# A second issuer for the weight loads of a decoder layer on eight cores

## The chip, the cores and the metric

The kernel runs on the 8 cores of one Trainium2 chip. The cores exchange nothing. The time is that of the slowest core in microseconds (us) of device time; lower is better. PE is TensorE, ACT is ScalarE, DVE is VectorE, POOL is GpSimd and SP is SyncE.

## What is computed

One inference step of one decoder layer, for a prompt of 256 tokens and for 8 sequences with 8 new tokens each, in float32, with shared weights (D = 2048, D_FF = 5632):

```python
mod = silu(cond) @ w_ada + b_ada                    # six vectors of 2048
u = x * (1 + sc1) + sh1
proj = u @ w_in                                     # q,k,v,f; retention q,k,v,g; gates ga,gb
oa = forgetting_attention(...); ob = groupnorm(retention(...)) * silu(gr)
merged = sigmoid(ga) * (oa @ w_pa) + sigmoid(gb) * (ob @ w_pb)
x = LN(ALPHA * x + g1 * (merged @ w_o))
a, bv = split((x * (1 + sc2) + sh2) @ w_up)
x = LN(ALPHA * x + g2 * ((gelu(causal_dwconv3(a)) * bv) @ w_down))
```

Each core does 32 prompt tokens and one of the 8 sequences, and the keys and values of all 256 prompt tokens. So each core reads all the weights: 365 MB of the 374 MB that it moves.

## The kernel before

**Weights as a stream.** The host lays all weights out as 696 chunks of 512 KB (128 partitions x 1024 float32) in the order of use. On the chip they go through a ring of buffers `raw`: 13 slots up to chunk 372, and four more from then on, in the space of x, once the last head's `attend` is done. `LEAVES[n]` (L206) is the chunk whose buffer chunk n takes over: n - 13, and n - 17 from chunk 373 (`GROWN`) on. Each slot has a semaphore `landed`; one semaphore `used` counts the chunks that PE is done with.

**Who loads.** SyncE issues every load in the order of use (L480 to L501). Load n waits for `used` to reach `LEAVES[n] + 1`. The four loads of the new slots wait for `attend` of the last head instead. Between the weights SyncE issues x (2.1 MB, behind load 15) and the rest of the constants (1.5 MB, behind load 33). GpSimd's own queue loads the small inputs, and the pages of the cache by indirect DMA.

**The order of all work.** `schedule()` writes one list, `SCHEDULE`, and all engines but SyncE walk it in order. An entry `("chunk", n, kind, index, c)` is PE's matmuls on chunk n; n is called a position here. Other entries come between them: `rows_of` (ScalarE copies a finished bank of 512 columns out), `turn` and `use` (PE transposes it, ScalarE or VectorE take it), `tile` (ScalarE copies k or v of a head), and the six jobs of each attention head. A chunk of kind ka, va, kr or vr (64 of the 696, one in four or five between chunks 40 and 335) is a *tile chunk*: it is split in a high part `w_hi` by ScalarE and a low part `w_lo` by VectorE, and PE does 24 matmuls on it, against four on any other. The split of chunk m stands at position m - 4: on ScalarE's list the entry of chunk n holds the splits of the chunks up to n + 4. A split waits for the chunk's landing, and ScalarE stays in it until then.

**What ScalarE does besides.** The Exp of c at the very start, all `rows_of` copies, the copies of each head, the high parts of u (`u_hi`, L719, one for each of the modulation's blocks 4 to 7), Gelu and the roots of the norms.

The stages, by chunk: up to about chunk 90 the modulation (ada) and head 0's keys and values; up to 359 the seven other heads with the rest of ada, the queries and gates between them; from 360 (`MERGE0`) on the products pa and pb, w_o, then w_up and w_down in turns.

Of the kernel before, what the change touches and what calls it, by code (L numbers as in the profile page):

```python
# [39 lines left out]
H = 8  # L40
# [17 lines left out]
RAW = 13  # L58
MORE = 4
# [134 lines left out]
CHUNKS = sum(u[3] for u in UNITS)  # L194
MERGE0 = next(e[1] for e in SCHEDULE if e[0] == "chunk" and e[2] == "pa")

GROWN = MERGE0 + RAW
SLOT = [n % RAW if n < GROWN else (RAW + n - GROWN if n < GROWN + MORE else None) for n in range(CHUNKS)]
# [5 lines left out]
SPLIT_CHUNKS = [n for n in range(CHUNKS) if not WHOLE[n]]  # L204
SPLIT_NO = {n: k for k, n in enumerate(SPLIT_CHUNKS)}
LEAVES = [n - RAW if n < GROWN else n - RAW - MORE for n in range(CHUNKS)]  # L206

AHEAD = [min(CHUNKS, n + 1 + (LEAD if n < MERGE0 else LATE_LEAD)) for n in range(CHUNKS)]
AHEAD = [max(AHEAD[0:n + 1]) for n in range(CHUNKS)]
# [34 lines left out]
def build(nc, a):  # L244
# [3 lines left out]
    def place(name, shape, dt=F32, offset=None):  # L248
        size = -(-int(np.prod(shape[1:])) * 4 // 32) * 32
        if offset is None:  # L250
            offset = top[0]
            top[0] += size
        assert offset + size <= limit, (name, offset, size, limit)
        return nc.alloc_sbuf_tensor_at(name, shape, dt, offset=offset)
# [12 lines left out]
    raw = [place(f"raw{s}", [P, CW]) for s in range(RAW)]  # L267
# [96 lines left out]
    def c_(name, rows=P, first=0, n=None):  # L364
        at, width = (CONST if name in CONST else FEW)[name]
        return (consts if name in CONST else few)[0:rows, at + first:at + first + (width if n is None else n)]
# [14 lines left out]
    with ctx:  # L381
# [6 lines left out]
        def sem(name):  # L388
            return ctx.enter_context(nc.semaphore(name))

        landed = [sem(f"landed{s}") for s in range(RAW + MORE)]
# [61 lines left out]
        def is_b_taken(eng, job, h):  # L453
            eng.wait_ge(b_taken, B_NO[job, h] + 1)
# [11 lines left out]
        def chunk_used(eng, n):  # L466
            eng.wait_ge(used, n + 1)
# [9 lines left out]
        last_tile_chunk = max(last_chunk["vr", H - 1], max(last_chunk[k, 3] for k in ("ga", "gb")))  # L477
        block = ctx.enter_context(nc.Block())

        @block.sync  # L480
        def _(sp):
            def load(n):

                if GROWN <= n < GROWN + MORE:
                    is_b_taken(sp, "attend", H - 1)
                elif n >= RAW:
                    chunk_used(sp, LEAVES[n])
                sp.dma_start(raw[SLOT[n]][:], a["w"][n, :, :]).then_inc(landed[SLOT[n]], 16)  # L488

            sp.dma_start(c_raw[:], a["c"]).then_inc(c_in, 16)  # L490
            for n in range(RAW):
                load(n)
                if n == 0:
                    sp.dma_start(c_("ident"), a["consts"][:, 0:P]).then_inc(ident_in, 16)
            for n in range(RAW, CHUNKS):
                load(n)
                if n == RAW + 2:
                    sp.dma_start(x[:], a["x"]).then_inc(x_in, 16)
                if n == RAW + 20:
                    sp.dma_start(consts[:, P:], a["consts"][:, P:]).then_inc(consts_in, 16)  # L500
                    sp.dma_start(few[:], a["few"]).then_inc(few_in, 16)  # L501

            sp.wait_ge(conv_kept, 2 * NFF)
            sp.dma_start(a["conv"], conv_out[:]).then_inc(out_done, 16)
            for s, made in ((Y_DVE, y_made), (Y_POOL, y_made_2)):
                sp.wait_ge(made, 1)
                sp.dma_start(a["y"][:, s, :], r[:, s, :]).then_inc(out_done, 16)
            for q in range(2):
                sp.wait_ge(state_out[q], 16 * (H // 2))
            sp.wait_ge(kept_out, 3 * 16)  # L510
            sp.wait_ge(out_done, 3 * 16)
# [205 lines left out]
        def _(act):  # L717
            def copy(out, in_, scale=1.0):
                return nc.scalar.activation(out, in_, ACT.Copy, scale=scale)  # L719

            def split(n):

                k = SPLIT_NO[n]
                if k >= HI:
                    chunk_used(act, SPLIT_CHUNKS[k - HI])
                act.wait_ge(landed[SLOT[n]], 16 * (FILLS[n] + 1))
                copy(w_hi[k % HI][:], raw[SLOT[n]][:]).then_inc(hi_made, 1)

            act.wait_ge(c_in, 16)
            nc.scalar.activation(c_exp[:], c_raw[:], ACT.Exp, scale=-1.0).then_inc(c_exp_made, 1)  # L730

            for e in SCHEDULE:
                what = e[0]
                if what == "chunk":
                    for n in SPLITS[e[1]]:
                        split(n)
                elif what == "rows_of":

                    unit, n = e[1:], ROWS_NO[e[1:]]
# [14 lines left out]
                elif what == "tile":  # L754
                    name, h = e[1:]
                    n, t = TILE_NO[name, h], tile[name][h % 2]
# [774 lines left out]
```

## Time and profile before

| | |
|---|---|
| median of 3 runs | 1192.24 us (1192.01 to 1213.03) |
| profiled execution | 1190.69 us |
| its span on the slowest core (core 2) | 1188.6 us |
| spans of the eight cores | 1182.9 to 1188.6 us |
| busy, share of the span | PE 82%, ACT 15%, DVE 13%, POOL 12% |
| moved by DMA | 374.35 MB, 315 GB/s over the span |

The busy time is that of one profiled execution. The span runs from the first to the last instruction of a core; the execution's own time is 2.1 us longer. The time of a load's issue belongs to the queue of the engine that issues it (SPq) and isn't counted as the engine's busy time. The highest of the three runs is one in which a die's cores ran slower, and it is left aside.

### The profile page before, as it was taken

The page shows a single profiled execution, that of the slowest core. Times are in us where ns is not written, and L with a number is a line of the kernel's source. Part 1 is how long each engine was busy: PE and PEld are TensorE (multiplying, and loading weights), DVE is VectorE, ACT ScalarE, POOL GpSimd, SP SyncE. Part 2 cuts the span into 40 slices and gives each one's busy share as a digit, 9 for nine tenths or more (in the row PEclk, how much of TensorE's full clock was granted, in tenths as well). Part 3 has the DMA queues.
Part 4 walks back from the last instruction along what each step waited for, and adds up shares of the span by engine and source line. Part 5 has one row for each costly group of instructions (what it writes and reads, how often), then busy time and mean ns, then how long its engine had stood idle before and what let it go on. Part 6 is the DMA issues. An engine that isn't in the chain of part 4 may idle for free.

```text
span 1188.6 us, 12683 instructions; the slowest of 8 cores (1182.9 to 1188.6 us)
## 1 busy us (share of the span) xinstructions
PE 975.1 (82%) x5194; PEld 452.5 (38%) x5194; DVE 158.5 (13%) x306; ACT 179.0 (15%) x357; POOL 144.7 (12%) x284
## 2 busy tenths in 40 slices
PE   5568679999999999999998877776776777776776
PEld 0116155666667676757663212221111111111112
DVE  0001111222222232222221001100000000000003
ACT  0001112222222222223221001100000000000001
POOL 2111211110101010101023000210111001110110
PEclk9788989999999999999999999999999999999999
DMA  8999999999999999999999999999999999999993
GB/s 260 335 325 329 331 328 323 313 330 317 323 330 300 286 310 300 296 293 288 321 314 314 335 328 330 333 325 329 335 328 332 332 324 333 330 331 328 327 332 119
DMA packets 103018, 374.35 MB, mean 315 GB/s; under 512 B 11922, under 2 KB 12494, under 8 KB 102706
## 3 DMA queue, kind: packets, MB, share of 16 engines
q1 hardware_dynamic: 101330, 369.22, 95.5%
q0 software_dynamic: 1632, 4.34, 1.2%
q8 instruction: 41, 0.67, 0.2%
q14 instruction: 15, 0.12, 0.1%
HBM read 371.67 MB, written 1.84 MB: 314 GB/s over the span
## 4 chain that ended last, share of the span: by engine, by line
DMA 56%; PE 42%; SPq 1%; DVE 1%; ACT 0%; issue 0%; POOL 0%; POOLq 0%; ACTq 0%; DVEq 0%
DMA raw<-in_w 56%; PE bank L1115 41%; PE bank L1121 1%; DVE w_lo L883 0%; SPq L488 0%; PE bank L1320 0%; ACT w_hi L719 0%; SPq L501 0%; SPq L500 0%; DVE r L883 0%; ACT k_swap L719 0%; POOL r L547 0%; POOLq L381 0%; DVE rstd L883 0%; DVE mu_sq L883 0%
## 5 line engine op out<-in xcount | busy, mean ns | idle before, releaser
L1115 PE MATMUL bank<-raw,rows 128*64 128x512 f32 x1152 | 300.4, 618 | 86.6 <-DMA raw<-in_w 84.4
L1115 PE MATMUL bank<-raw,c_silu_of 128*32 128x512 f32 x768 | 160.5, 642 | 44.0 <-DMA raw<-in_w 36.8
L1115 PE MATMUL bank<-u_lo,w_hi 128*128 128x266 f32 x512 | 156.1, 305 | 15.0 <-DVE w_lo L883 15.0
L1115 PEld LDWEIGHTS bank<-raw,rows 128*64 128x64 f32 x1152 | 63.6, 136 | 269.3 <-DMA raw<-in_w 197.4
L1115 PE MATMUL bank<-u_hi,w_lo 128*128 128x266 f32 x512 | 150.5, 294 | 0.0
L1115 PE MATMUL bank<-u_hi,w_hi 128*128 128x266 f32 x512 | 150.4, 294 | 0.0
L719 ACT ACTIVATE row_buf<-bank 128x512 f32<-128x512 f32 x76 | 45.2, 595 | 517.3 <-PE bank L1115 517.3
L1115 PEld LDWEIGHTS bank<-u_lo,w_hi 128*128 128x128 f32 x512 | 100.7, 197 | 58.2 <-issue 51.2
L1115 PE MATMUL bank<-raw,hidden 128*64 128x512 f32 x352 | 93.5, 615 | 34.6 <-DMA raw<-in_w 34.0
L883 DVE TENSOR_TENSOR w_lo<-raw,w_hi 128x1024 fp32r<-128x1024 f32 x64 | 82.3, 1296 | 230.9 <-ACT w_hi L719 230.8
L1115 PEld LDWEIGHTS bank<-u_hi,w_hi 128*128 128x128 f32 x512 | 101.0, 197 | 0.0
L1115 PEld LDWEIGHTS bank<-u_hi,w_lo 128*128 128x128 f32 x512 | 100.9, 197 | 0.0
L719 ACT ACTIVATE w_hi<-raw 128x1024 fp32r<-128x1024 f32 x64 | 66.7, 1051 | 41.1 <-DMA raw<-in_w 41.0
L1115 PEld LDWEIGHTS bank<-raw,c_silu_of 128*32 128x32 f32 x768 | 25.8, 112 | 120.4 <-DMA raw<-in_w 77.6
L883 DVE TENSOR_TENSOR hidden<-conv,bank 128x168 f32<-128x168 f32 x11 | 3.6, 329 | 399.2 <-PE bank L1115 399.2
L1115 PEld LDWEIGHTS bank<-raw,hidden 128*64 128x64 f32 x352 | 18.3, 135 | 99.9 <-DMA raw<-in_w 80.9
L1115 PEld LDWEIGHTS bank<-sum_rows,row_buf 128*128 128x128 f32 x328 | 39.8, 191 | 25.7 <-issue 23.7
L699 POOL COPY a_ext<-s_conv 128x8 f32<-128x8 f32 x11 | 2.1, 191 | 355.4 <-ACTq L813 355.4
L1115 PE MATMUL bank<-raw,merged 128*64 128x512 f32 x128 | 34.5, 617 | 12.9 <-DMA raw<-in_w 12.7
L1115 PE MATMUL bank<-sum_rows,row_buf 128*128 128x42 f32 x328 | 44.1, 286 | 0.0
L619 POOL TENSOR_SCALAR probs<-probs,smx 42x522 f32<-42x522 f32 x8 | 13.0, 1625 | 205.9 <-DVE smx L1054 205.9
L1115 PEld LDWEIGHTS bank<-pick,row_buf 128*128 128x128 f32 x192 | 24.1, 197 | 14.3 <-issue 9.9
(225 smaller groups left out, 546.2 us busy)
## 6 DMA issues: line engine op xcount, KB each, us to landing
raw<-in_w SPq DMA_DIRECT2D x696, 512.0 KB, 18.6
x<-in_x SPq DMA_DIRECT2D x1, 2128.0 KB, 23.2
consts<-in_consts SPq DMA_DIRECT2D x1, 1106.5 KB, 22.4
state<-in_state POOLq DMA_DIRECT2D x1, 512.0 KB, 11.1
out_ret_prompt<-state_p POOLq DMA_DIRECT2D x8, 64.0 KB, 6.3
out_ret_sample<-state POOLq DMA_DIRECT2D x1, 512.0 KB, 9.2
few<-in_few SPq DMA_DIRECT2D x1, 427.2 KB
out_kv_new<-kv_own POOLq DMA_DIRECT2D x1, 336.0 KB, 8.0
```

Source lines behind the costliest of these rows:

```text
L619: nc.gpsimd.tensor_scalar(probs[:], probs[:], smx[:, 5:6], None, ALU.mult).then_inc(probs_made, 1)
L699: nc.gpsimd.tensor_copy(a_ext[q][:, :, QP:QP + 2], s_conv[:, k, :]).then_inc(hist, 1)
L719: return nc.scalar.activation(out, in_, ACT.Copy, scale=scale)
L883: return nc.vector.tensor_tensor(out, in0, in1, op)
L1115: return nc.tensor.matmul(out, lhsT, rhs, start=start, stop=stop, skip_group_check=True)
L1121: ins = nc.tensor.transpose(out[0:m, c * P:(c + 1) * P], src[:, c * P:c * P + m], c_("ident"))
```

## The change

Odd chunks, but for those of the four new slots, are loaded by ScalarE, the others by SyncE, with the same `load`. ScalarE issues the first six odd ones (1 to 11) ahead of its Exp. Every later one stands in its walk through the schedule at position `LEAVES[n] + 3`, ahead of the splits of that position, and waits there for `used` as before. All loads of x and of the constants stay with SyncE, behind the chunk of the same number. As 13 and 17 are odd, an odd chunk takes over the buffer of an even one, and ScalarE's loads stand at odd positions.

```diff
+def by_act(n):
+    return n % 2 == 1 and not GROWN <= n < GROWN + MORE
+
+
+ACT_LOADS = {}
+for _n in range(RAW, CHUNKS):
+    if by_act(_n):
+        ACT_LOADS.setdefault(LEAVES[_n] + 3, []).append(_n)
...
+        def load(eng, n):
+
+            if GROWN <= n < GROWN + MORE:
+                is_b_taken(eng, "attend", H - 1)
+            elif n >= RAW:
+                chunk_used(eng, LEAVES[n])
+            eng.dma_start(raw[SLOT[n]][:], a["w"][n, :, :]).then_inc(landed[SLOT[n]], 16)
+
         @block.sync
...
             for n in range(RAW):
-                load(n)
+                if not by_act(n):
+                    load(sp, n)
                 if n == 0:
                     sp.dma_start(c_("ident"), a["consts"][:, 0:P]).then_inc(ident_in, 16)
             for n in range(RAW, CHUNKS):
-                load(n)
+                if not by_act(n):
+                    load(sp, n)
                 if n == RAW + 2:
                     sp.dma_start(x[:], a["x"]).then_inc(x_in, 16)
...
+            for n in range(RAW):
+                if by_act(n):
+                    load(act, n)
             act.wait_ge(c_in, 16)
             nc.scalar.activation(c_exp[:], c_raw[:], ACT.Exp, scale=-1.0).then_inc(c_exp_made, 1)
 
             for e in SCHEDULE:
                 what = e[0]
                 if what == "chunk":
+                    for n in ACT_LOADS.get(e[1], []):
+                        load(act, n)
                     for n in SPLITS[e[1]]:
                         split(n)
```

## Rows read from the trace of the kernel before

**Rows 1.** The page's slices: PE, DMA engines (tenths busy) and GB/s, 40 equal slices.

```profile
PE   5568679999999999999998877776776777776776
...
DMA  8999999999999999999999999999999999999993
GB/s 260 335 325 329 331 328 323 313 330 317 323 330 300 286 310 300 296 293 288 321 314 314 335 328 330 333 325 329 335 328 332 332 324 333 330 331 328 327 332 119
```

**Rows 2.** Busy time by stretch: each engine's us (instructions), PE's granted clock, DMA share, GB/s.

```profile
60.00:170.00 110.00, 78.42 (x418) 37.48 (x416) 12.34 (x16) 14.56 (x18) 17.66 (x37) 0.92 1.00 328
...
200.00:620.00 420.00, 415.91 (x2683) 268.87 (x2675) 106.67 (x188) 108.90 (x219) 54.47 (x69) 0.98 0.97 309
620.00:636.00 16.00, 15.26 (x110) 7.09 (x109) 4.63 (x6) 5.23 (x12) 4.29 (x7) 1.00 1.00 326
636.00:1165.00 529.00, 388.12 (x1612) 103.70 (x1611) 16.08 (x47) 31.52 (x74) 48.12 (x122) 0.99 1.00 329
```

**Rows 3.** The page's DMA queue of the weights, and the chain by engine.

```profile
q1 hardware_dynamic: 101330, 369.22, 95.5%
...
DMA 56%; PE 42%; SPq 1%; DVE 1%; ACT 0%; issue 0%; POOL 0%; POOLq 0%; ACTq 0%; DVEq 0%
```

**Rows 4.** SyncE's weight loads at 60:170, 200:620 and 636:1165 us (min/median/max).

```profile
L488 SPq DMA_DIRECT2D raw<-in_w x63: 327/1057/4154, 60.0 to 168.9; - x63
...
DMA to landing us min/median/max: 12.0/19.5/26.2
...
L488 SPq DMA_DIRECT2D raw<-in_w x246: 327/328/1688, 200.9 to 618.4; - x123
...
DMA to landing us min/median/max: 3.8/8.0/11.6
...
L488 SPq DMA_DIRECT2D raw<-in_w x324: 328/1360/4654, 636.0 to 1159.0; - x162
...
DMA to landing us min/median/max: 15.8/19.3/21.7
```

**Rows 5.** SyncE's queue at the start: start us, us, engine, line, what.

```profile
1.20 0.42 SPq L488 DMA_DIRECT2D raw<-in_w  x1
...
2.14 17.80 SPq L488 DMA_DIRECT2D raw<-in_w  x15
19.98 1.38 SPq L498 DMA_DIRECT2D x<-in_x  x1
```

**Rows 6.** The Exp, PE's first weight load, and PE behind x, in order of time.

```profile
2.91 0.23 ACT L730 ACTIVATE c_exp<-c_raw 128x32 f32<-128x32 f32 x1 [0.87 <-DMA c_raw<-in_c]
...
6.82 0.22 PEld L1115 LDWEIGHTS bank<-raw,c_silu_of 128*32 128x32 f32 x4 [6.82 <-issue]
...
44.78 1.92 PE L1115 MATMUL bank<-raw,c_silu_of 128*32 128x512 f32 x4 [6.80 <-DMA raw<-in_w]
```

**Rows 7.** ScalarE around positions 35 to 46, and PE at the same time.

```profile
77.69 1.09 ACT L719 ACTIVATE u_hi<-x 128x1064 fp32r<-128x1064 f32 x1 [7.08 <-POOL x L562]
88.59 1.06 ACT L719 ACTIVATE w_hi<-raw 128x1024 fp32r<-128x1024 f32 x1 [9.81 <-DMA raw<-in_w]
...
104.50 1.06 ACT L719 ACTIVATE w_hi<-raw 128x1024 fp32r<-128x1024 f32 x1 [12.63 <-DMA raw<-in_w]
...
79.77 4.98 PE L1115 MATMUL bank<-raw,c_silu_of 128*32 128x512 f32 x16 [5.98 <-DMA raw<-in_w]
...
91.05 0.56 PE L1115 MATMUL bank<-u_lo,w_hi 128*128 128x266 f32 x1 [2.77 <-DVE w_lo L883]
...
99.29 4.74 PE L1115 MATMUL bank<-raw,c_silu_of 128*32 128x512 f32 x32
```

**Rows 8.** PE's waits from 200 to 620 us: us in total, times, longest.

```profile
PE bank L1115 <- DVE w_lo L883: 4.1, 2, 2.0
```

**Rows 9.** The copies of kr, the low part, and PE behind it.

```profile
304.36 0.79 ACT L719 ACTIVATE k_swap<-bank 64x266 f32<-64x266 f32 x2
...
306.25 3.10 DVE L883 TENSOR_TENSOR w_lo<-raw,w_hi 128x1024 fp32r<-128x1024 f32 x2 [6.72 <-ACT w_hi L719]
...
307.81 0.36 PE L1115 MATMUL bank<-u_lo,w_hi 128*128 128x266 f32 x1 [2.05 <-DVE w_lo L883]
```

**Rows 10.** PE on a chunk of the last eight.

```profile
1168.56 1.08 PE L1115 MATMUL bank<-raw,hidden 128*64 128x512 f32 x4 [0.32 <-DMA raw<-in_w]
```

**Rows 11.** Two stretches of 10 us in the middle, columns as in rows 2.

```profile
270.00:280.00 10.00, 10.00 (x68) 5.73 (x68) 3.76 (x10) 3.59 (x6) 1.60 (x1) 1.00 0.99 346
...
310.00:320.00 10.00, 10.00 (x59) 6.98 (x58) 0.17 (x1) 0.00 (x0) 0.00 (x0) 0.88 1.01 333
```

More of the change, by code:

```diff
@@ L478, in build @@
         block = ctx.enter_context(nc.Block())
+        def load(eng, n):
[4 more added lines that the diff above has]
+            eng.dma_start(raw[SLOT[n]][:], a["w"][n, :, :]).then_inc(landed[SLOT[n]], 16)
         @block.sync
         def _(sp):
[L482 to L488, printed above, removed]
             sp.dma_start(c_raw[:], a["c"]).then_inc(c_in, 16)
             for n in range(RAW):
-                load(n)
+                if not by_act(n):
+                    load(sp, n)
                 if n == 0:
```

## The prediction

> **What bounds the kernel now.** I read the slices of the span first, then the busy time by stretch, the chain that ended last, the loads' own rows, and last the engines around single waits. The slices show the DMA row at 9 from the second slice to the last but one, at 286 to 335 GB/s, while PE runs from 5 to 9 [rows 1]. The stretches split this in three [rows 2]. From 60 to 170 us and from 636 to 1165 us the DMA share is 1.00 at 328 and 329 GB/s and PE is busy for 78 of 110 and 388 of 529 us: PE waits for chunks. From 200 to 620 us PE is busy for 415.9 of 420 us and the DMA moves 309 GB/s: PE sets the pace and the ring is refilled as fast as it is emptied. The chain agrees, 56% weight transfers and 42% matmuls, SyncE's queue 1%; and the one queue's packets fill 95.5% of the time of all 16 DMA engines [rows 3]. So there are three things to ask of the change: does it move more bytes a second in the bound stretches, does it ever leave the DMA without work there, and does it make PE wait in the middle.
>
> **Sizes that I use.** A chunk takes 110/63 = 1.75 us in the first bound stretch (x, the constants and the pages travel there too), 529/324 = 1.63 us in the last, and 420/246 = 1.71 us between [rows 2, 4]. A load's issue holds SyncE for 1.06 us (median) in the first, 1.36 us in the last, 0.33 us between; from issue to landing it is 19.5, 19.3 and 8.0 us, at most 26.2, 21.7 and 11.6 [rows 4]. 19.3/1.63 is 12 chunks in flight, of a ring of 17; 8.0/1.71 is 5 of 13.
>
> **Part 1, two queues in place of one.** Bytes, sizes and slots are unchanged. Where the DMA share is 1.00, a second queue has no idle time to fill, so I cost the transfers at nothing. The bounds: the best 40th of the span moved 335 GB/s [rows 1], which over the 639 us of both bound stretches at 328 to 329 GB/s would be 639 x (1 - 329/335) = 11 us less; nothing shows what switching costs, and I allow the same 11 us the other way. SyncE's issue time, 1.36 us of every 1.63, is not worth anything to save: with 12 chunks in flight its lateness is hidden. The Trainium skill ("DMA: Bandwidth & Descriptors", Issuing engines are not separate dma queues) says that DMAs issued from several engines run on the same 16 DMA engines and that this only saves sequencer time; by it the term is 0, as by the rows. The same page (Queues, rings and completion order) has each engine go round-robin between the queues; by it a pair of chunks would land together, the even or odd one up to one chunk time later than now, which is 1.6 us once at each place where PE hangs on a single landing.
>
> **Part 2, the start.** Six loads stand ahead of the Exp on ScalarE. SyncE's first fifteen took 17.8 us, 1.2 each, the first ones 0.42 [rows 5], so the Exp moves from 2.9 us to somewhere between 5.4 and 10 us, and PE's first matmul from 6.8 us to 7 to 12. What hides it: PE stands idle for 6.8 us before 44.8 us, waiting for the chunk behind x [rows 6]. Cost 0. Without that cover it would be 0 to 5 us. x now stands behind eight chunks of SyncE's queue instead of sixteen, and shares the DMA with ScalarE's queue; it may land some 6 us later (2.1 MB at half the rate). Its user has room: PE's first matmul on u is at 91.05 us and waits for a chunk's split, not for u [rows 7]. Cost 0.
>
> **Part 3, ScalarE's loads come late.** ScalarE works through the schedule in order and reaches position L+3 only when its earlier entries are done. They wait for PE up to there, so a load is 0 to 3 chunks late, more where ScalarE is held by something else. In the middle stretch: 13 slots ahead less 3 chunks and the chunk in work leaves 9 x 1.71 = 15 us until PE needs it, against 8.0 us to land (longest 11.6). A tile chunk's split runs four chunks ahead of PE; the load is issued 6 x 1.71 = 10.3 us before that, so the longest landings are some 1.3 us late for the split, and the split and its low part need 1.06 + 1.55 us [rows 7, 9] of the 4 x 1.71 us that remain. PE doesn't see it. The issues themselves add 0.33 us to ScalarE. They stand at odd positions, right ahead of the splits of odd chunks. PE waits for a low part only twice in the whole stretch, 4.1 us together [rows 8], and the wait that I followed is that of an even chunk, behind the three copies of kr [rows 9]: no load lies between. I take 0.5 us; if each of the 32 splits of an odd chunk went straight to PE it would be 32 x 0.33 = 10.5 us. Behind an issuing ScalarE are queued the row copies, the head's copies and the splits, and behind them PE and VectorE; ScalarE is busy for 109 of these 420 us, and 123 issues add 40.
>
> **Part 4, into the last stretch.** Between 620 and 636 us PE eats the stored chunks and catches up with the DMA. Loads that were issued up to 3 chunks late have the DMA that much less ahead, half of the chunks by up to 5 us. I take 1 us, bounds 0 and 3.
>
> **Part 5, the last stretch.** Loads are 17 ahead here and only 12 are in flight, so SyncE today issues some 4 chunks after the buffer came free. Three chunks late is no later than that. ScalarE is busy for 31.5 of 529 us, so an issue of 1.36 us in front of its copies is covered by the chunks that PE waits for anyway. Cost 0. At the end the last pair may land together: PE then has one more chunk to do behind the last landing, 1.08 us [rows 10]. I take 1 us.
>
> **Part 6, the first bound stretch.** Here ScalarE is held longest: 9.8 us and 12.6 us for the landing of a chunk that it is to split [rows 7]. In that time its loads aren't issued. The DMA has SyncE's half of the ring, six to seven chunks or 10 to 12 us, plus two or three of ScalarE's. That is just enough; I take 1 us, bounds 0 and 28 (below).
>
> **The sum.** 0.5 + 1 + 1 + 1 = 3.5 us more. The profiled execution took 1190.7 us around a span of 1188.6; 1194.2 with the change. The median shown is 1.5 us above that execution, so 1195 us. A measurement of this kernel can tell about 2% (24 us) from no change, so this is no change.
>
> **Rivals.** (a) *Held-back loads, slower.* At 78.8 us ScalarE has position 36 behind it but for the split of chunk 40, which it starts at 88.59 and ends at 89.65 [rows 7]. The loads at positions 37 and later wait for that. Load 47 goes into the buffer of chunk 34, the first of the four from 79.77, done by about 81 us, so it is issued 8 us late; PE comes to chunk 47 at about 102 (the sixth of the eight chunks from 99.29) [rows 7]. 12.5 us are left where loads of this stretch take 19.5: 7 us too late. Some four such places (the splits of 40, 50, 76 and 86) would give 28 us, 1220. It decides as soon as both queues are empty or PE's pace, not the DMA's, is lost: a late chunk costs nothing while the other queue still has work. Against it: ScalarE's queue is the shorter one then, so its load isn't behind twelve others. (b) *Two queues carry more, faster.* In the middle stretch one window of 10 us reached 346 GB/s [rows 11]; if both bound stretches held that, 639 x (1 - 329/346) = 31 us less, 1161. For it: the DMA isn't at its best rate all the time. Against it: it is never idle either. The Trainium skill ("DMA: Bandwidth & Descriptors", Specifications) puts the limit per core at about 358 GB/s; by it there would be 8% to win, 52 us, and what this trace shows is 329. (c) *ScalarE's issues are slow, slower.* If each held ScalarE for the 1.36 us of the bound stretch in the middle too, the 32 odd splits would be late by that: up to 44 us, and each idle spell of PE would cost clock as well (0.88 in the ten us behind the wait of 2.05 us, 1.00 where there is none) [rows 9, 11]. Against it: between 200 and 620 us the issue takes 0.33 us. It decides when an issue takes longer than the room that the split has before PE. I price it at half, 22 us, 1214. (d) *The change does little at all*, since SyncE's issues weren't late: that is the forecast itself.
>
> **How the numbers follow.** Forecast 74%; (a) 11%, (b) 9%, (c) 6%. The range takes in the bounds of the forecast (11 us for the rate either way, 3 for the hand-over, 2 or 3 for the rest) and reaches into (a) and (c): 1180 to 1214. Faster by over 2% is (b) in most of its cases, 0.08; slower by over 2% is (a) and half of (c), 0.13; the rest is 0.79.
>
> **What the profile after would show.** Two issuers of the weight loads, ScalarE with 346 (348 odd ones less two of the new slots) and SyncE with 350; the DMA share still 1.00 and 325 to 333 GB/s from 636 to 1165 us; SyncE's issue nearer 0.33 than 1.36 us, since it has half the loads; landings of SyncE's loads longer than ScalarE's where ScalarE is late; PE busy for all but a few us from 200 to 620 with no new wait for landings; the Exp after 5 us. Wrong would be: a DMA share under 0.98 from 60 to 170 us with PE waiting for odd chunks (a), a rate above 335 GB/s (b), waits of PE for the low parts of odd chunks (c).

## The result: 1199.18 us against 1192.24, and the profile after

| | before | after |
|---|---|---|
| median of 5 runs | 1192.24 us (1191.77 to 1213.03) | 1199.18 us (1197.75 to 1271.05) |
| ratio | | 1.0051 [1.0038, 1.0064] |
| profiled execution, span of its slowest core | 1190.69, 1188.6 us | 1198.3, 1196.5 us |

The highest run on each side is one in which cores of a die ran slower; the ratios here and below leave such runs out. 0.5% is 6 us. That is far less than the 2% on which the chances were given, and more than zero. The medians are 6.9 us apart; the forecast's sum had 3.5 us more. (Its 1195 us is that sum rounded down: 1190.7 + 3.5 + 1.5 is 1195.7.)

The page of the kernel after: slices as in [rows 1], then the queues and the chain as in [rows 3].

```profile
PE   2548769999999999999998766876666666666775
...
DMA  8999998999999898999899999999999999999993
GB/s 266 335 322 288 332 319 275 339 326 319 327 321 318 283 310 271 319 287 318 288 323 323 333 325 324 334 326 327 333 325 326 330 327 328 330 324 328 331 329 126
...
q1 hardware_dynamic: 51506, 187.79, 48.4%
q10 hardware_dynamic: 49824, 181.43, 46.3%
...
DMA 52%; PE 45%; DVE 1%; ACT 1%; SPq 0%; issue 0%; POOL 0%; ACTq 0%; POOLq 0%; DVEq 0%
```

One queue with 95.5% of the 16 engines' time has become two with 48.4 and 46.3%. In the last third of the span PE's digit is mostly 6 where it was 7. Read alone, that looks like a PE that does less. The stretches, with columns as in [rows 2]:

```profile
60.00:170.00 110.00, 74.73 (x426) 36.37 (x428) 13.91 (x18) 14.28 (x19) 17.62 (x37) 0.79 0.98 315
170.00:200.00 30.00, 26.25 (x146) 16.98 (x142) 5.12 (x10) 8.42 (x16) 4.20 (x10) 0.81 0.88 279
200.00:620.00 420.00, 415.90 (x2693) 270.85 (x2692) 105.44 (x182) 111.91 (x219) 52.09 (x68) 0.98 0.96 311
...
640.00:1165.00 525.00, 364.48 (x1610) 123.00 (x1604) 16.19 (x47) 32.20 (x75) 48.10 (x122) 0.96 1.00 328
```

The middle is what it was: PE busy for 415.90 of 420 us (415.91 before). The last stretch is still bound by the DMA, at 328 GB/s with a share of 1.00. Its number of matmuls is the same too (x1610 against x1612 in a stretch 4 us longer). PE's busy time is lower since it now takes the chunks in pairs. PE around 800 us, of the kernel after and then of the kernel before:

```profile
801.86 1.94 PE L1132 MATMUL bank<-raw,rows 128*64 128x512 f32 x8 [1.32 <-DMA raw<-in_w]
...
808.12 1.94 PE L1132 MATMUL bank<-raw,rows 128*64 128x512 f32 x8 [1.31 <-DMA raw<-in_w]
```

```profile
799.93 1.08 PE L1115 MATMUL bank<-raw,rows 128*64 128x512 f32 x4 [0.42 <-DMA raw<-in_w]
801.49 1.08 PE L1115 MATMUL bank<-raw,rows 128*64 128x512 f32 x4 [0.48 <-DMA raw<-in_w]
```

Two chunks in one go are 1.94 us, two by themselves 2 x 1.08. So busy and idle sums have moved without the end having moved by as much. PE's granted clock has moved too, in the first bound stretch from 0.92 to 0.79; what that is worth is asked behind the experiments. Of what the loads did, the rows of the loads tell more. From 700 to 1150 us, SyncE's and then ScalarE's (issue ns min/median/max; who waited, us and times; issue to landing):

```profile
L496 SPq DMA_DIRECT2D raw<-in_w x140: 327/328/328, 700.9 to 1147.3; - x140
...
  PEld bank L1132: 171.4, 93
  PE bank L1132: 141.8, 120
...
DMA to landing us min/median/max: 24.6/26.8/28.4
```

```profile
L496 ACTq DMA_DIRECT2D raw<-in_w x140: 333/334/785, 700.1 to 1147.3; - x140
...
DMA to landing us min/median/max: 13.8/16.9/19.1
```

Before, every load took about 19.3 us [rows 4]. Now SyncE's take 26.8 and ScalarE's 16.9, with the same bytes in each queue, for 450 us. All of PE's waits are for SyncE's loads, the even chunks, and no load of ScalarE's was waited for once. The waits alone don't say what this costs, as PE waited for loads before the change as well.

**Where PE falls behind.** From the semaphores in the trace one can read, for each chunk, when it landed and when PE was done with the chunk before it. The difference is how far *ahead* the chunk is (negative: PE wants it first). The table is worked out from the traces, with medians over the eight cores: the us that PE took from chunk 352 to four later ones, the ahead of even and of odd chunks from 420 to 540, and the ratio to the kernel before. The kernels e1 to e9 are the experiments below; a_again and a_third are the changed kernel again. *Lead* below is the difference of the two columns of ahead. Each row of times is one profiled execution; the last column is measured on several runs.

| | to 360 | to 372 | to 380 | to 408 | even | odd | ratio |
|---|---|---|---|---|---|---|---|
| before | 7.9 | 27.5 | 40.3 | 85.4 | -0.4 | -0.3 | |
| after | 14.7 | 30.5 | 47.4 | 91.2 | -1.2 | 8.6 | 1.0051 [1.0038, 1.0064] |
| a_again | 14.2 | 29.7 | 45.0 | 89.5 | -1.1 | 8.1 | (too few runs) |
| a_third | 13.3 | 29.5 | 46.7 | 89.9 | -1.2 | 8.5 | 1.0050 [1.0032, 1.0068] |
| e1_balanced | 14.3 | 37.8 | 47.0 | 87.2 | 3.5 | -1.0 | 1.0024 [0.9967, 1.0081] |
| e2_one_queue_late | 13.6 | 29.2 | 39.7 | 85.1 | -0.4 | -0.3 | 1.0009 [0.9946, 1.0073] |
| e3_two_only_late | 6.5 | 32.2 | 48.7 | 88.4 | -1.1 | 9.9 | 1.0029 [0.9973, 1.0085] |
| e4_wider_skew | 14.1 | 30.2 | 49.2 | 93.4 | -1.0 | 11.1 | 1.0097 [1.0008, 1.0187] |
| e5_earlier | 8.4 | 28.5 | 47.6 | 91.2 | -1.1 | 11.6 | 1.0034 [0.9994, 1.0075] |
| e6_one_of_two | 13.0 | 32.5 | 41.9 | 85.3 | -1.1 | 2.4 | 1.0044 [1.0006, 1.0081] |
| e7_balanced_earlier | 8.3 | 28.0 | 39.0 | 83.4 | 0.9 | -1.0 | 1.0005 [0.9966, 1.0044] |
| e8_four_on_act | 13.8 | 44.9 | 54.3 | 86.1 | 1.5 | -1.0 | 1.0024 [1.0007, 1.0042] |
| e9_one_queue_late_again | 14.0 | 29.7 | 40.1 | 84.7 | -0.4 | -0.3 | 0.9989 [0.9964, 1.0014] |

The kernel after is not behind at chunk 344 (621.1 us against 621.9). It loses 6.8 us up to chunk 360, has half of that back by 372, loses again up to 380, and keeps 5.8 us at 408. From chunk 416 to 656 the kernel before took 384.0 and the kernel after 387.8 us. The ratios' intervals are mostly as wide as the effect: of the kernels with two queues to the end, only the changed kernel (1.0051 and 1.0050) stands clear of e9's 0.9989 [0.9964, 1.0014]. For the others the argument rests on the chunks' times.

### The profile page after: what moved, and what is told of

It is laid out like the page before. It is cut to its first block, busy times and chain, and to the rows that moved or that the text cites. A ratio compares the mean times of both kernels' runs of the same rounds, so it can differ in the third digit from the quotient of the medians.

```text
span 1196.5 us, 12683 instructions; the slowest of 8 cores (1192.9 to 1196.5 us)
## 1 busy us (share of the span) xinstructions
PE 943.8 (79%) x5194; PEld 471.2 (39%) x5194; DVE 157.5 (13%) x306; ACT 181.3 (15%) x357; POOL 143.6 (12%) x284
## 3 DMA queue, kind: packets, MB, share of 16 engines
q1 hardware_dynamic: 51506, 187.79, 48.4%
q10 hardware_dynamic: 49824, 181.43, 46.3%
## 4 chain that ended last, share of the span: by engine, by line
DMA 52%; PE 45%; DVE 1%; ACT 1%; SPq 0%; issue 0%; POOL 0%; ACTq 0%; POOLq 0%; DVEq 0%
DMA raw<-in_w 52%; PE bank L1132 44%; PE bank L1138 1%; DVE w_lo L900 0%; SPq L496 0%; ACT w_hi L731 0%; PE bank L1337 0%; DVE r L900 0%; ACT k_swap L731 0%; POOL r L559 0%; ACTq L496 0%; POOLq L391 0%; ACT row_buf L731 0%; DVE rstd L900 0%; DVE mu_sq L900 0%
## 5 line engine op out<-in xcount | busy, mean ns | idle before, releaser
L1132 PE MATMUL bank<-raw,rows 128*64 128x512 f32 x1152 | 289.5, 624 | 98.4 <-DMA raw<-in_w 98.2
L1132 PE MATMUL bank<-raw,c_silu_of 128*32 128x512 f32 x768 | 145.0, 689 | 65.8 <-DMA raw<-in_w 65.7
L1132 PEld LDWEIGHTS bank<-raw,rows 128*64 128x64 f32 x1152 | 73.7, 139 | 259.5 <-DMA raw<-in_w 123.6
L1132 PE MATMUL bank<-raw,hidden 128*64 128x512 f32 x352 | 88.3, 625 | 39.8 <-DMA raw<-in_w 39.8
L1132 PEld LDWEIGHTS bank<-raw,c_silu_of 128*32 128x32 f32 x768 | 23.1, 115 | 126.3 <-DMA raw<-in_w 72.9
L1132 PEld LDWEIGHTS bank<-raw,hidden 128*64 128x64 f32 x352 | 23.0, 139 | 94.9 <-issue 48.9
L1132 PE MATMUL bank<-raw,merged 128*64 128x512 f32 x128 | 31.4, 606 | 16.0 <-DMA raw<-in_w 16.0
L1132 PEld LDWEIGHTS bank<-pick,row_buf 128*128 128x128 f32 x192 | 28.2, 225 | 17.6 <-issue 12.4
## 6 DMA issues: line engine op xcount, KB each, us to landing
state<-in_state POOLq DMA_DIRECT2D x1, 512.0 KB, 13.7
```

Of the source, the lines that this page charges most:

```text
L1132: return nc.tensor.matmul(out, lhsT, rhs, start=start, stop=stop, skip_group_check=True)
```

## The experiments

Three theories stood at the start. The expectations give the lead by means over chunks, which a few landings put down to a wrong chunk pull about (the changed kernel's is 8 us there); the table and the text have medians (9.8 us). **A, a standing lead:** the DMA engines serve both queues equally, so a queue that is given more to carry at the start of the bound stretch stays behind by it. PE takes chunks in order, so the other queue's early landings are worth nothing to it. **B:** two queues carry less than one (the 384.0 against 387.8 us). **C:** ScalarE's late issues cost the time, which is rival (a) of the prediction. All edits are of the kernel after.

**e1_balanced: the new slots' odd loads go to ScalarE.** In the changed kernel SyncE issues all four loads of the new slots, 373 to 376, in a row.

```diff
-    return n % 2 == 1 and not GROWN <= n < GROWN + MORE
+    return n % 2 == 1
...
-        ACT_LOADS.setdefault(LEAVES[_n] + 3, []).append(_n)
+        ACT_LOADS.setdefault(MERGE0 if GROWN <= _n < GROWN + MORE else LEAVES[_n] + 3, []).append(_n)
```

> Undoes one part: the two odd loads of the four new slots go to ScalarE as well (at position 360), so SyncE's queue isn't given four chunks in a row. Theory A, a standing lead: the engines share themselves equally between the two queues, so whatever one queue is ahead at chunk 373 it stays ahead to the end, and PE, which takes chunks in order, is behind by half of it; in the changed kernel odd chunks land some 8 us before they are needed and even ones 1 us after. It expects the lead to be gone (odd and even landings both about 1 us after the need), used(392) back by about 4 us, and 1194 to 1196 us. Rival B, two queues move fewer bytes a second: 329 to 326 GB/s from 700 to 1150 us, 0.9%, and no more than that matters: 1197 to 1199, as the changed kernel. Rival C, late issues of ScalarE: nothing changes either, 1197 to 1199.

Measured 1.0024 [0.9967, 1.0081], which decides nothing by itself. A had expected the lead to be gone. It changed sides: e1's even chunks are 3.5 us early, its odd ones 1.0 late. The rows of ScalarE's loads from 700 to 1150 us now have the waits that SyncE's had:

```profile
L496 ACTq DMA_DIRECT2D raw<-in_w x140: 334/335/680, 704.8 to 1148.5; - x140
...
  PEld bank L1132: 233.8, 129
  PE bank L1132: 126.8, 102
...
DMA to landing us min/median/max: 21.4/25.6/27.9
```

The reason lies in the place of the loads, as e7 below confirms by moving load 371 ahead of them. 373 and 375 stand at position 360 of ScalarE's list, load 371 at 361, so the two went ahead of it; 371 landed 7.4 us after PE wanted it. The lead is 4.5 instead of 9.8 us, and 1.8 us are lost at chunk 408 instead of 5.8.

**e2_one_queue_late and e9_one_queue_late_again: ScalarE loads only up to chunk 372.** All late issues of ScalarE in the first two stages stay; the last stretch has one queue. The same kernel ran twice, the second time beside a_third.

```diff
-    return n % 2 == 1 and not GROWN <= n < GROWN + MORE
+    return n % 2 == 1 and n < GROWN
```

> Does one part alone: ScalarE loads odd chunks only up to 371, SyncE everything from 373 on. A and B both expect no loss, 1190 to 1193 us: the early lead is worked off in the middle stretch, where PE sets the pace, and the last stretch has one queue at its old rate. C, whose latest issues (up to 11 us) are all before chunk 110, expects most of the loss to stay: 1196 to 1199.

> ScalarE loads odd chunks up to 371 only, SyncE all from 373 on, once more. A: within 1 us of the kernel before; chunks 344 to 392 take 68 us as before the change.

Measured 1.0009 [0.9946, 1.0073], too wide to tell A from C, and 0.9989 [0.9964, 1.0014] beside a_third's 1.0050 [1.0032, 1.0068], which does. From chunk 344 to 392 e9 took 68.9 us, like the kernel before, and a_third 74.3. ScalarE in e9 is held by a landing as in the kernel after, and issues behind it two loads that were due:

```profile
93.14 1.06 ACT L731 ACTIVATE w_hi<-raw 128x1024 fp32r<-128x1024 f32 x1 [13.04 <-DMA raw<-in_w]
93.15 0.83 ACTq L496 DMA_DIRECT2D raw<-in_w  x2
```

So the late issues, alone, cost nothing that lasts: C falls. They do cost something on the way. In e9 as in the kernel after PE takes 14 us to chunk 360 instead of 7.9. Loads 357 and 359 were issued 3.6 and 3.1 us late and landed 0.6 and 2.7 us after PE wanted them. But e9 is level again by chunk 380 (40.1 against 40.3). The DMA was not idle meanwhile: its share was 1.00 from 620 to 640 us and 0.99 in the 20 us behind. From 700 us on e9's only queue looks like [rows 4], issue time and landing both:

```profile
L496 SPq DMA_DIRECT2D raw<-in_w x283: 327/1348/4017, 699.3 to 1143.6; - x142
DMA to landing us min/median/max: 17.1/18.9/20.8
```

**e3_two_only_late: ScalarE loads only from chunk 377 on.**

```diff
-    return n % 2 == 1 and not GROWN <= n < GROWN + MORE
+    return n % 2 == 1 and n >= GROWN + MORE
```

> Does the other part alone: ScalarE loads odd chunks only from 377 on; the first 377 are SyncE's. ScalarE's queue is empty when it begins, with 12 chunks waiting in SyncE's, so A expects a longer lead than in the changed kernel (odd chunks 10 us or more ahead of the need) and a loss of 7 to 12 us: 1199 to 1204. B expects 1196 to 1197 (the rate alone), C 1192 to 1194.

Measured 1.0029 [0.9973, 1.0085]. A's 7 to 12 us are 0.6 to 1.0%, and the interval takes in most of that. ScalarE's queue starts empty here, and the lead is longer than the changed kernel's, 11.0 us, but differs by core (odd chunks 2.3 to 12.1 us ahead). The loss at 408 is smaller, 3.0 us, and that is below what A gave. The kernel has no delay at chunk 360 (6.5 us) and 8.4 us of loss at 380 (48.7 against 40.3), so the loss doesn't come from the early stages.

**e4_wider_skew: four more odd loads, 377 to 383, go to SyncE.**

```diff
-    return n % 2 == 1 and not GROWN <= n < GROWN + MORE
+    return n % 2 == 1 and not GROWN <= n < GROWN + 12
```

> Doubles the suspected cause: SyncE also takes the odd chunks 377 to 383, four more. A expects ScalarE's lead to grow by up to four chunks, odd landings 14 us or more before the need, and 3 to 7 us more than the changed kernel: 1201 to 1206. B and C expect no difference from it, 1197 to 1199.

Measured 1.0097 [1.0008, 1.0187]. It is the slowest of all by its median, but the interval takes in the changed kernel's 1.0051. Odd chunks are 11.1 us ahead (A had expected 14 or more), and 8.0 us are lost at chunk 408, the most of any profile. More skew, more loss, with the late issues as they were.

**a_again and a_third: the changed kernel on the chips of the other runs.**

> The changed kernel once more, so that it stands on one chip with the others. A, a standing lead of one queue over the other (odd chunks 8 us ahead of even ones in the last stretch), prices half the lead: 4 us plus one chunk at each hand-over, 5 to 7 us above the kernel before. B, a lower rate with two queues, expects the same sum but spread over the last stretch, 0.9% from chunk 416 to 656.

> The changed kernel again, on one chip with the next one. A: 5 to 7 us above the kernel before, 70% of it or more between chunks 344 and 392.

a_again has no ratio; its fastest run took 1187.4 us, where most runs of the kernel before beside it took 1178 to 1184. a_third gave 1.0050 [1.0032, 1.0068], 5.9 us, and its 74.3 us from chunk 344 to 392 are 5.4 more than the kernel before took there. Both show the lead again, 9.2 and 9.7 us. Their chunks 416 to 656 took 379.3 and 381.4 us, where e9 took 379.4 and e2 381.8. The last stretch of a_third and of e9, on the same chip:

```profile
640.00:1165.00 525.00, 366.50 (x1617) 121.98 (x1614) 16.02 (x46) 31.52 (x74) 48.13 (x122) 0.97 1.00 331
```

```profile
640.00:1165.00 525.00, 397.35 (x1654) 108.84 (x1652) 18.41 (x54) 32.72 (x76) 47.82 (x118) 0.99 0.99 331
```

331 GB/s with two queues and with one: B falls. The 3.8 us between the first two profiles did not come back: a_third took 2.0 us more than e9 there, a_again none.

**e5_earlier: ScalarE issues one chunk behind the last use instead of three.**

```diff
-        ACT_LOADS.setdefault(LEAVES[_n] + 3, []).append(_n)
+        ACT_LOADS.setdefault(LEAVES[_n] + 1, []).append(_n)
```

> Changes one size: ScalarE's loads stand one position behind the last use of the buffer instead of three; else the changed kernel. A expects the same lead or a slightly longer one (ScalarE's loads come earlier, so odd chunks are further ahead): 0 to 1 us above the changed kernel. C, the late issues, expects 3 us or more below it.

Measured 1.0034 [0.9994, 1.0075]. The delay at chunk 360 is gone (8.4 us), which shows that it came from the issues, and the loss at 380 is there in full (47.6). C had expected 3 us or more below the changed kernel; the two ratios can't tell that, the chunks' times can, and by them C falls from this side too. ScalarE's loads, from 700 to 1150 us, landed sooner still after their issue, and again none was waited for:

```profile
L496 ACTq DMA_DIRECT2D raw<-in_w x141: 334/334/357, 700.4 to 1146.8; - x141
...
DMA to landing us min/median/max: 9.8/12.8/14.6
```

The lead is 12.7 us, 3 more than the changed kernel's, and the loss at 408 the same 5.8 us, where A gave more.

**e6_one_of_two: as e1, but ScalarE takes only 373, SyncE takes 375.**

```diff
-    return n % 2 == 1 and not GROWN <= n < GROWN + MORE
+    return n % 2 == 1 and n != GROWN + 2
```

> Of the two odd loads of the new slots ScalarE takes one (373), SyncE the other three. With none the odd chunks lead by 8 us, with both the even ones lead by 4 us. A expects a lead of about 2 us for the odd ones and 1 to 2 us above the kernel before, the least of all with two queues in the last stretch. B expects 4 to 5 us above it.

The place of the new slots' loads is e1's. The lead is 3.5 us for the odd ones, and chunk 408 is on time (85.3). The ratio, 1.0044 [1.0006, 1.0081], is higher than the lead explains. It is 5 us, which B had expected and A had not (1 to 2 us). The interval takes in 0.1%, but eight of e6's runs lie between 1183.3 and 1187.2 us, about as slow as e5's with its lead of 12.7 us, and most of the kernel before beside them between 1178 and 1184. A lower rate is not the reason (332 GB/s from 640 to 1165 us). So e6 stands against the account given here, and what cost it the time is open.

**e7_balanced_earlier: e1 and e5 together.**

```diff
-        ACT_LOADS.setdefault(LEAVES[_n] + 3, []).append(_n)
+        ACT_LOADS.setdefault(MERGE0 if GROWN <= _n < GROWN + MORE else LEAVES[_n] + 1, []).append(_n)
```

> Both odd loads of the new slots on ScalarE, and its loads one position behind the last use instead of three. In the kernel with both at three positions the even chunks came to lead by 4 us; A puts that down to ScalarE's late issues around chunk 360 and expects a lead of 2 us or less and 0 to 2 us above the kernel before. If the lead of even chunks stays at 4 us, it comes from elsewhere, and the time stays 2 to 3 us above the kernel before.

Measured 1.0005 [0.9966, 1.0044]. With two queues to the end nothing is lost that this interval could show, though it would hide 2 us: e7's fastest run took 1180.5 us, the fastest of the kernel before beside it 1178.2. The lead is 1.9 us, as expected, with no delay at 360, and chunk 408 is 2.0 us early. SyncE's loads and then ScalarE's, 700 to 1150 us:

```profile
L496 SPq DMA_DIRECT2D raw<-in_w x141: 327/328/328, 702.6 to 1148.8; - x141
...
DMA to landing us min/median/max: 20.5/24.4/25.9
```

```profile
L496 ACTq DMA_DIRECT2D raw<-in_w x141: 333/334/357, 700.1 to 1146.6; - x141
...
  PEld bank L1132: 249.6, 136
  PE bank L1132: 136.3, 116
...
DMA to landing us min/median/max: 22.0/26.4/28.6
```

24.4 and 26.4 us are nearly level. PE's waits are still all for one queue, and nearly as long in sum as in the kernel after (136.3 against 141.8 us). So the sum of the waits doesn't show the loss, and the distance of the two landing times tells the kernels apart.

**e8_four_on_act: all four loads of the new slots go to ScalarE.** The other two lines are e1's.

```diff
-    return n % 2 == 1 and not GROWN <= n < GROWN + MORE
+    return n % 2 == 1 or GROWN <= n < GROWN + MORE
```

> Turns the suspected cause round: ScalarE takes all four loads of the new slots (at position 360), SyncE none. A expects the even chunks to lead, by the 4 us seen with two on each side and 6 to 8 us more, and the loss to be back, 5 to 8 us above the kernel before, though SyncE now has fewer loads and ScalarE more. If the loss came from odd chunks or from ScalarE's lateness as such, it would be 3 to 4 us as with two on each side.

Measured 1.0024 [1.0007, 1.0042], about 3 us, and not the mirror of the changed kernel that A expected (5 to 8 us): the lead is 2.5 us. By the time alone this is what the expectation gave for a loss from ScalarE's lateness. The trace tells what happened instead. ScalarE issued the four at position 360 ahead of load 371, which was issued at 639.6 us and landed at 669.1. PE on the chunk:

```profile
653.63 1.08 PE L1132 MATMUL bank<-raw,ob 128*64 128x512 f32 x4
669.16 4.21 PE L1132 MATMUL bank<-raw,ob 128*64 128x512 f32 x12 [14.44 <-DMA raw<-in_w]
```

PE stood for 14.44 us and freed no buffer, and so SyncE had nothing to issue: load 386 at 652.7 us, 388 at 671.2. While SyncE's queue was short of loads, ScalarE's had the DMA and caught up. The stop levelled the queues: on this core load 380 landed 21.9 us and load 379 8.1 us ahead, loads 392 and 391 7.4 and 6.1 us. PE took 54.3 us to chunk 380, and 86.1 to 408, 0.7 behind the kernel before. By these times a stop of 14 us of PE cost less in the end than a standing lead of 10 us; the two ratios' intervals overlap.

**The clock, a rival that none of the three theories names.** From 60 to 170 us PE's granted clock was 0.86 to 0.92 on the eight cores of the kernel before, 0.73 to 0.83 in the kernel after, and 0.75 to 0.79 in e9, which lost nothing. In e3, which lost time, it was 0.88 to 0.91. So the lower clock of that stretch is not the cause. From 640 to 1165 us it was 0.98 to 1.00 before and 0.96 to 0.98 after, but 0.97 to 0.99 in e7 as well.

## Why the prediction was right, and where it was not

**The bound, right.** The DMA share and the rate of the last stretch are 1.00 and 328 GB/s, as in [rows 2]; the rates of one and of two queues are equal on the same chip (331). Part 1 had costed them at nothing, with 11 us either way as bounds. The Trainium skill ("DMA: Bandwidth & Descriptors", Issuing engines are not separate dma queues) says that DMAs issued from several engines run on the same 16 DMA engines; the two equal rates agree. Rival (b) falls.

**SyncE's issue, right.** 1.36 us [rows 4] became 0.328, and as forecast nothing was gained by it.

**The start, right in its cost.** The Exp begins at 5.55 us (forecast 5.4 to 10), PE at 9.62 (7 to 12), and both lie well ahead of the wait behind x:

```profile
5.55 0.23 ACT L745 ACTIVATE c_exp<-c_raw 128x32 f32<-128x32 f32 x1
...
9.62 1.93 PE L1132 MATMUL bank<-raw,c_silu_of 128*32 128x512 f32 x8 [9.62 <-DMA raw<-in_w]
...
51.08 1.93 PE L1132 MATMUL bank<-raw,c_silu_of 128*32 128x512 f32 x8 [10.77 <-DMA raw<-in_w]
```

That wait was 6.80 us [rows 6] and is longer now. Part 2 expected x to land later in SyncE's queue and saw only its user; the chunks behind x in that queue are later too. PE was 3.5 us behind at chunk 40 (101.8 against 98.3 us) and level at chunk 60 (123.6 against 123.4): from chunk 48 to 52 it took 8.3 us where it had taken 12.7. So the delay was made up while the DMA still set the pace, by shorter waits. From chunk 60 to 344 the two kernels took 497.5 and 498.5 us.

**Part 6 and rival (a): seen, and without effect.** ScalarE around positions 36 to 47 of the kernel after, to be held against [rows 7]:

```profile
81.95 1.09 ACT L731 ACTIVATE u_hi<-x 128x1064 fp32r<-128x1064 f32 x1 [8.77 <-POOL x L574]
95.47 1.06 ACT L731 ACTIVATE w_hi<-raw 128x1024 fp32r<-128x1024 f32 x1 [12.42 <-DMA raw<-in_w]
95.47 1.02 ACTq L496 DMA_DIRECT2D raw<-in_w  x2
```

The rival said that load 47 would be issued 8 us late and land 7 us too late. It was issued 7.8 us late, at 95.5. It landed at 104.7, 9.2 us later and not 19.5, and 5.1 us before PE wanted it. What stood against the rival decided it: the late queue is the short one. The sign of the rival was to be a DMA share under 0.98 from 60 to 170 us, with PE waiting for odd chunks. The share was 0.98, and 0.88 in the 30 us behind (before: 1.00 in both). PE did wait for odd chunks:

```profile
L496 ACTq DMA_DIRECT2D raw<-in_w x29: 334/353/795, 61.9 to 160.5; - x29
...
  PEld bank L1132: 18.3, 11
  PE bank L1132: 8.4, 8
```

So the sign was all but met and the cost was not there: PE was level at chunk 60.

**Part 3, right.** In the middle there are the same 415.9 us and two waits for low parts, 4.1 us together, as in [rows 8]; ScalarE's issue took 0.336 us in the median. Rival (c) falls:

```profile
PE bank L1132 <- DVE w_lo L900: 4.1, 2, 2.1
```

**Part 4, the step that missed.** "Into the last stretch" stood at 1 us with 0 and 3 as bounds, for loads that come up to three chunks late. Two things happen there. The lateness costs 6.8 us at chunk 360, twice my upper bound, and is paid back by 380 where nothing else intervenes (e2, e9). What I had not in the sum at all are the four loads of the new slots in a row on SyncE's queue. In the trace of the kernel after they are issued from 645.7 to 647.9 us. Load 377, ScalarE's, issued at 649.8, lands at 666.6, 8.9 us before PE wants it. Load 378, SyncE's, issued at 651.5, lands at 677.1, 0.3 us after. This is the standing lead, 9.8 us in the median. At chunk 408 the kernel after was 5.8 us behind and a_third 4.5, in place of 1.

**How large, and why.** The queues advance in step, each landing one chunk in 2 x 1.63 us. Odd chunks 9.8 us ahead of even ones are 9.8/3.26 = 3.0 chunks that have been carried and can't be used: 3.0 x 1.63 = 4.9 us of transfer. That is half the lead, an estimate. Measured at 408 are 5.8, 4.1 and 4.5 in the three profiles of the changed kernel. For e1, half the lead gives 2.2 (measured 1.8), for e8 1.3 (0.7), for e5 6.4 (5.8), for e4 6.0 (8.0), for e3 5.5 (3.0), for e6 1.8 (-0.1), for e7 1.0 (-2.0). The kernels with a lead under 5 us lost -2.0 to 1.8 us and those with 9 us or more 3.0 to 8.0. Within each group the order doesn't hold, and the single values are off by up to 3 us.

The whole time says nearly the same. The fastest run of each kernel took longer than the fastest of the kernel before beside it by 0.7 (e9), 0.8 (e2), 1.5 (e8), 2.3 (e7), 3.9 (e1), 4.7 (e3), 5.1 (e6), 6.3 (a_third), 6.8 (e5), 9.2 (a_again, of two runs) and 10.9 us (e4). Only e6 is out of its group.

**Part 5, the working missed.** The sequel of Part 1 was there: I applied equal service of the queues (the Trainium skill, "DMA: Bandwidth & Descriptors", Queues, rings and completion order: each engine goes round-robin over the queues that have work) to pairs that land together, one chunk time at each place. The landings of 26.8 and 16.9 us agree with that rule. I had not asked what it does to a queue that begins with more in it: nothing in it evens the two out, as long as both have work. (e4's lead, the widest at first, did shrink along the stretch, from 13.7 us at chunks 380 to 420 to 11.4 at 540 to 690.) The 1 us at the end was not seen (chunks 656 to 695 took 60.1 us, before 62.0). The 1.36 us that an issue on ScalarE was allowed to take were 0.334.

The total was near because the missed term is small beside a span of 1190 us, and in part by luck. Of the 3.5 us forecast, 2.5 stood for things that left no loss (Part 3's 0.5, and 1 each of Parts 5 and 6), and what was lost stood at 1. Left open: what makes single kernels differ from half the lead by 2 to 3 us (one profile each), and where e6's 5 us come from.

No kernel here beats the one before. Level with it is e9 (two queues only up to chunk 372), and within its interval e7 (two queues to the end, evenly loaded).

## What to carry to other kernels

When one stream that is used in order is split over two queues, count what each queue carries besides its share (here, loads issued together when buffers are added) at the point where the stream becomes DMA-bound. Here the lead of one queue over the other stayed to the end, and about half of it was lost, give or take 3 us. Compare the issue-to-landing time of the two queues and ask who is waited for; here the sum of the waits (136.3 against 141.8 us) and the DMA's share (1.00) showed nothing of it. A delay inside a stretch is a cost only if it is still there at the end of the stretch: put two profiles side by side chunk by chunk before you explain a wait.

## What the runs showed that I had not expected

- Two queues held a lead for some 300 chunks, 500 us: in the kernel after 9.7 us at chunks 380 to 420, 9.8 at 420 to 540, 9.9 at 540 to 690, and 9.2 to 9.8 in three profiles on two chips.
- A load in the less filled queue lands in 13 to 17 us (e5, after) at the same time at which the other's take 27, at the same total rate.
- The 1.36 us of a load's issue [rows 4] are no fixed cost of issuing: with every second load given to the other queue, an issue took 0.328 us on the same engine in the same stretch. That the fuller queue holds up the issue is my reading; the landings (19.3 us at 1.63 us each, and 26.8 at 3.26) give an estimate of 12 loads in the queue against 8.
- ScalarE's issues take 0.33 to 0.35 us in the median, and one can begin together with a copy instead of ahead of it (ScalarE of the kernel after; the second line spans two issues and the time between):

```profile
645.34 0.60 ACT L731 ACTIVATE row_buf<-bank 128x512 f32<-128x512 f32 x1 [9.31 <-PE bank L1132]
645.35 4.79 ACTq L496 DMA_DIRECT2D raw<-in_w  x2
```
